# Output weights stored by column halves, a third chunk split ahead of the residual stream, and the row preparation of the second mixer placed later

## The chip, the cores and the metric

The kernel runs on the 8 cores of one Trainium2 chip. Each core computes its own output rows and no core waits for another. The metric is the device time of the slowest core, in microseconds (us); lower is better. TensorE is PE in the rows, VectorE is DVE, ScalarE is ACT, GpSimd is POOL, and SyncE is SP; SPq is SP's instruction queue, which issues the weight loads.

## What is computed

One inference step of a decoder with two layers, for 512 prompt positions and 8 samples. Each layer has three sub-layers: a SwiGLU feed-forward, a token mixer (attention and retention in layer 0, a short gated convolution in layer 1), and a second feed-forward. That makes six sub-layers, n = 0 to 5; n = 1 is the first mixer, n = 4 the second. Cut to what matters here:

```
for each sub-layer n with shift sh, scale sc and gate g from the conditioning vector:
    h = x * (1 + sc) + sh
    f = (silu(h @ w_a) * (h @ w_b)) @ w_out            # feed-forward, inner width 2816, gate 0.5 * g
        or  (b * conv3(c * u)) @ w_out,  b, c, u = split(h @ w_in)     # second mixer
    x = layernorm(4 ** 0.25 * x + g * f) * ln_g + ln_b
```

All of it is float32. Matrix products are made from three products of split operands: a matrix is split into a rounded "high" part and the remainder, the "low" part.

## The kernel before

**Rows.** Sub-layer 0 works on all 512 columns. From the output product of n = 1 on, a core holds only its own 68 rows (66 prompt rows and 2 sample slots), so each weight matrix is read once for 68 rows.

**The stream of weights.** All weights come as 166 chunks of 1 MB (128 partitions by 2048 float32), in one fixed order (`STREAM`). `AT` gives a chunk's number. SP loads chunk after chunk into 11 slots, `raw`: chunk c is issued when chunk c - 11 has been split. ACT makes the high part (`w_hi`, L1090) and DVE the low part (`w_lo = raw - w_hi`, L1320), into three sets: chunk c's high part waits until TensorE is done with chunk c - 3 (`w_used`). TensorE then runs 12 matmuls of 512 columns on it. ACT and DVE call `cut_until(last)`, which makes all splits up to that chunk. Both engines work in program order, so whatever stands ahead of a split delays it.

**Chunk numbers.** 47 to 50 are the output weights of n = 1. 51 to 83 belong to n = 2 (22 input chunks, two for each of 11 groups g, then 11 output chunks), 84 to 116 to n = 3, 117 to 128 to the input of n = 4 (six groups c0, u0, b0, c1, u1, b1), 129 to 132 to its output, 133 to 165 to n = 5.

**Output product.** An output chunk g holds 256 rows of `w_out` by all 1024 columns, so each chunk adds to both column halves (PSUM banks 4 and 5). In the last chunk the first half is finished first (`half_out`), then the second (`w_used`).

**Norm.** `norm(n)` on DVE takes each half from PSUM: times gate, plus residual, statistics (L1690 to L1692, three instructions a half). Then come the mean, the next sub-layer's row `h_row` in halves (L1697, L1705), which TensorE transposes (L1022), the split of chunk last + 2, the low part of the transposed row (L1711), and last the residual stream itself: three instructions on 68x1024 (L1715 to L1717). The last of them signals `mods_free`, on which POOL issues the eight loads of the next gate, norm and modulation rows (`load_norm`, `load_next`; `m_gate`, `m_lng`, `m_lnb`, `m_sc`, `m_sh`), in that order.

**Row preparation.** `prepare(n, step)` folds those rows into each other on DVE. Step 0 waits until all eight loads have landed (and halves the gate in a feed-forward, L1674); steps 1, 2 and 3 are one 68x1024 instruction each (L1676, L1679, L1681). In feed-forwards it runs in input groups 4 to 7. In the second mixer it runs in groups 2 to 5, so step 0 stands behind the split of chunk 124.

**Second mixer.** DVE makes `cu` (L1794) from ACT's copy `c_sb`, then `convolve(half)` (L1762 to L1778). ACT's part of it, `high_mixed` (L1284), stands ahead of its later splits. The transposes L1060 (`turn_mixed`) feed it; the output product waits for `mix_lo`.

Of the kernel before, what the change touches and what calls it, by code (L numbers as in the profile page):

```python
# [120 lines left out]

def column_positions(core):

    own = [(OWN * core - HALO + k) % SEQ for k in range(PR)]
    rest = [p for p in range(SEQ) if p not in set(own)]
    if core == NCORES - 1:
        return np.array(own + rest[-SLOTS:] + rest[:-SLOTS])
    return np.array(own + [-1] * SLOTS + rest[:-SLOTS])
# [90 lines left out]
def lay_weights(w_ffn_in, w_ffn_out, w_in_even, w_out_even, w_in_odd, w_out_odd):  # L219
# [6 lines left out]
    for c, (side, n, g, q) in enumerate(STREAM):  # L226
        if side == "in":
            k = slice(q * 512, q * 512 + 512)
            if n in FFN:
                w = w_ffn_in[n // 3, (n % 3) // 2]  # L230
                v = np.concatenate([w[k, g * GW:(g + 1) * GW], w[k, DFF + g * GW:DFF + (g + 1) * GW]], axis=1)
            elif n == EVEN:
                v = even[k, starts[EVEN_GROUPS[g]]:starts[EVEN_GROUPS[g]] + MIX]
            else:
                at = odd_start[ODD_GROUPS[g][0]] + 512 * int(ODD_GROUPS[g][1])
                v = w_in_odd[0][k, at:at + 512]
            out[c] = v.reshape(4, 128, 512).transpose(1, 0, 2).reshape(128, CHUNK)
        else:
            w = w_ffn_out[n // 3, (n % 3) // 2] if n in FFN else (w_out_even if n == EVEN else w_out_odd)[0]
            out[c] = w[g * 256:(g + 1) * 256].reshape(2, 128, D).transpose(1, 0, 2).reshape(128, CHUNK)  # L240
# [15 lines left out]
def build_step(nc, a, out):  # L256
# [7 lines left out]
    with ExitStack() as ctx:  # L264
# [420 lines left out]
        def _(pe):  # L685
# [319 lines left out]
            def out_product(n, g, left):  # L1005

                w = weights(AT["out", n, g, 0])
                final = g == (FG if n in FFN else 4) - 1
                for half in range(2):
                    for t in range(2):  # L1010
                        mm = parts(ps[0:ROWS, 4 + half, :], [v[:, 2 * g + t, :] for v in left], w(t * D + half * 512, 512),
                                   g == 0 and t == 0, final and t == 1)
                    if final and half == 0:
                        mm.then_inc(ev("half_out"), 1)
# [24 lines left out]
            for n in range(EVEN + 1, NSUB):  # L1039
                if n in FFN:  # L1040
# [7 lines left out]
                    for g in range(FG):  # L1048
                        pe.wait_ge(*late("g_lo", n, g + 1))
# [3 lines left out]
                else:  # L1053
# [15 lines left out]
                    for g in range(4):  # L1069
                        pe.wait_ge(ev("mix_lo"), 1 if g < 2 else 2)  # L1070
# [6 lines left out]
        def _(act):  # L1077
# [180 lines left out]
            high_row(EVEN + 1)  # L1258
            for n in range(EVEN + 1, NSUB):
# [46 lines left out]
                if n + 1 < NSUB:  # L1306
                    high_row(n + 1)


        @block.vector  # L1310
        def _(dve):
# [371 lines left out]

            def norm(n):

                last = AT["out", n, (FG if n in FFN else 4) - 1, 0]
                for half in range(2):
                    w = slice(half * 512, half * 512 + 512)
                    dve.wait_ge(*((ev("w_used"), last + 1) if half else (ev("half_out"), n)))
                    chain(dve.tensor_tensor(y_weighted[:, w], ps[0:ROWS, 4 + half, :], m_gate[0:ROWS, w], ALU.mult))  # L1690
                    chain(dve.scalar_tensor_tensor(own_x[:, w], own_x[:, w], ALPHA, y_weighted[:, w], ALU.mult, ALU.add))  # L1691
                    link(dve.bn_stats(stats[0:ROWS, half, :], own_x[:, w]))  # L1692
                u = mean_of(ROWS)
                if n + 1 < NSUB:
# [13 lines left out]
                    for half in range(2):  # L1708
# [3 lines left out]
                                          ).then_inc(ev("h_lo"), 1)  # L1712
                else:
# [7 lines left out]
            for g in range(4):  # L1721
# [3 lines left out]
                prepare(EVEN, g)  # L1725
            norm(EVEN)
            for n in range(EVEN + 1, NSUB):
                if n in FFN:
# [18 lines left out]
                    for g in range(FG):  # L1747
# [3 lines left out]
                        if g == 0:  # L1751
                            low_hidden(FG - 1)
                else:
# [30 lines left out]
                    for g, name in enumerate(ODD_GROUPS):  # L1784
# [3 lines left out]
                        if g >= 2:  # L1788
                            prepare(n, g - 2)
# [9 lines left out]
                    for g in range(3):  # L1799
                        c = AT["out", n, g, 0]  # L1800
                        cut_until(c + lead(c))
                norm(n)
# [62 lines left out]
```

## Time and profile before

| | us |
|---|---|
| median of 3 runs | 1163.86 |
| lowest and highest run | 1163.21, 1254.44 |
| the profiled execution | 1168.82 |
| span of its slowest core, core 6 | 1167.0 |
| spans of its other cores | 1156.7 to 1162.2 |

| engine, core 6 | busy us | share of the span |
|---|---|---|
| TensorE, matmuls | 1034.9 | 89% |
| VectorE | 728.7 | 62% |
| ScalarE | 430.7 | 37% |
| GpSimd | 61.9 | 5% |

The rows further down are of core 6. A row of the timeline gives the start of an instruction in us from the start of the span, its duration, engine, line, names of what it writes and reads, and the engine's idle time before it with what ended it. The span's stages: attention ends at about 750 us; n = 2 runs to 876 us, n = 3 to 980 us, n = 4 (the second mixer) to 1059 us, n = 5 to the end.

### The profile page before, as it was taken

Reading aid. Unit: us, or ns where it says so; the run is one execution under the profiler, and the core shown is the slowest. Engines: PE = TensorE matmul, PEld = TensorE weight load, DVE = VectorE, ACT = ScalarE, POOL = GpSimd, SP = SyncE. Lnnn points to the kernel's source line nnn. Section 1 sums busy time; section 2 is a strip of 40 time slices with the busy share of each in tenths; the row PEclk is TensorE's granted clock in tenths of the full one; section 3 lists DMA queues with packets and bytes.
Section 4 is the critical chain, followed back from the end, with each engine's and each line's share of the span. In section 5 each row is a group of like instructions: output and inputs, shape, how many; then the busy total and the mean of one; then the engine's idle time right before and its main releaser. Section 6 shows DMA issues by size and latency. Waiting matters only on the chain.

```text
span 1167.0 us, 11709 instructions; the slowest of 8 cores (1156.7 to 1167.0 us)
## 1 busy us (share of the span) xinstructions
PE 1034.9 (89%) x4721; PEld 673.7 (58%) x4721; DVE 728.7 (62%) x744; ACT 430.7 (37%) x409; POOL 61.9 (5%) x70
## 2 busy tenths in 40 slices
PE   5497999999999999958998789969989997767995
PEld 1264567866668766746785357635545564434663
DVE  0644355455553455575533575499989989589986
ACT  1212122112222122222324531347767775435773
POOL 0200000000000000027000201010001001000000
PEclk9889899999999999988999855789999998888998
DMA  7988786268883377641323815769999999967970
GB/s 230 327 308 243 257 295 257 108 229 287 294 289 139 131 290 294 168 164 44 108 109 138 294 38 190 227 233 348 337 341 313 358 343 333 329 233 231 342 282 10
DMA packets 42170, 276.98 MB, mean 237 GB/s; under 512 B 6440, under 2 KB 6824, under 8 KB 10884
## 3 DMA queue, kind: packets, MB, share of 16 engines
q1 hardware_dynamic: 38852, 261.37, 64.6%
q0 software_dynamic: 3264, 14.86, 4.1%
q8 instruction: 37, 0.61, 0.2%
q14 instruction: 17, 0.14, 0.1%
HBM read 274.76 MB, written 1.44 MB: 237 GB/s over the span
## 4 chain that ended last, share of the span: by engine, by line
PE 69%; DVE 16%; DMA 7%; ACT 4%; issue 2%; POOL 1%; SPq 1%; DVEq 0%; ACTq 0%
PE ps L690 55%; PE ps L711 6%; DVE w_lo L1320 6%; DMA ada_w<-w_ada 2%; ACT w_hi L1090 2%; DMA m_sh<-mods 2%; DMA e_lnb<-ln_b 1%; PE ps L924 1%; DMA const<-t_const 1%; PE ps L948 1%; POOL h_rows L633 1%; PE ps L735 1%; PE ps L952 1%; DMA out_k<-kf_own 1%; DVE x L1691 1%
## 5 line engine op out<-in xcount | busy, mean ns | idle before, releaser
L1320 DVE TENSOR_TENSOR w_lo<-raw,w_hi 128x2048 fp32r<-128x2048 f32 x166 | 379.1, 2290 | 284.7 <-ACT w_hi L1090 270.8
L1090 ACT ACTIVATE w_hi<-raw 128x2048 fp32r<-128x2048 f32 x166 | 317.3, 1913 | 331.3 <-PE ps L690 319.5
L690 PE MATMUL ps<-w_hi,h_hi 128*68 128x512 f32 (+1 forms) x416 | 167.0, 402 | 22.5 <-DVE w_lo L1320 19.0
L690 PE MATMUL ps<-w_hi,h_lo 128*68 128x512 f32 (+1 forms) x416 | 165.3, 397 | 0.0
L690 PE MATMUL ps<-w_lo,h_hi 128*68 128x512 f32 (+1 forms) x416 | 165.0, 397 | 0.0
L690 PE MATMUL ps<-h_hi,w_hi 128*128 128x512 f32 x384 | 159.1, 414 | 1.4 <-DVE h_lo L1359 1.4
L690 PE MATMUL ps<-h_lo,w_hi 128*128 128x512 f32 x384 | 151.4, 394 | 0.0
L690 PE MATMUL ps<-h_hi,w_lo 128*128 128x512 f32 x384 | 151.1, 393 | 0.0
L690 PEld LDWEIGHTS ps<-h_hi,w_hi 128*128 128x128 f32 x384 | 73.0, 190 | 69.5 <-issue 54.5
L690 PEld LDWEIGHTS ps<-w_hi,h_hi 128*68 128x68 f32 (+1 forms) x416 | 63.3, 152 | 57.9 <-DVE w_lo L1320 23.0
L711 PE MATMUL ps<-ada_w,cond_act 128*32 128x512 f32 x576 | 78.9, 623 | 10.2 <-DMA ada_w<-w_ada 10.2
L690 PEld LDWEIGHTS ps<-w_lo,h_hi 128*68 128x68 f32 (+1 forms) x416 | 63.0, 151 | 34.0 <-issue 1.0
L690 PEld LDWEIGHTS ps<-h_lo,w_hi 128*128 128x128 f32 x384 | 72.9, 190 | 16.6
L690 PEld LDWEIGHTS ps<-h_hi,w_lo 128*128 128x128 f32 x384 | 73.2, 191 | 13.3
L690 PEld LDWEIGHTS ps<-w_hi,h_lo 128*68 128x68 f32 (+1 forms) x416 | 63.3, 152 | 30.4 <-issue 1.0
L690 PE MATMUL ps<-w_hi,g_hi 128*128 128x512 f32 x176 | 68.6, 390 | 0.2
L690 PE MATMUL ps<-w_lo,g_hi 128*128 128x512 f32 x176 | 68.5, 389 | 0.0
L690 PE MATMUL ps<-w_hi,g_lo 128*128 128x512 f32 x176 | 68.5, 389 | 0.0
L690 PE MATMUL ps<-w_hi,hid_hi 128*68 128x512 f32 x148 | 59.9, 405 | 3.7 <-DVE w_lo L1320 3.7
L690 PE MATMUL ps<-w_hi,hid_lo 128*68 128x512 f32 x148 | 59.5, 402 | 0.0
L690 PE MATMUL ps<-w_lo,hid_hi 128*68 128x512 f32 x148 | 59.3, 401 | 0.0
L1131 ACT ACTIVATE silu_big<-ps 128x512 f32<-128x512 f32 x22 | 13.1, 598 | 97.7 <-PE ps L690 97.7
(278 smaller groups left out, 1028.3 us busy)
## 6 DMA issues: line engine op xcount, KB each, us to landing
raw<-w_all SPq DMA_DIRECT2D x166, 1024.0 KB, 12.6
ada_w<-w_ada SPq DMA_DIRECT2D x72, 1024.0 KB, 9.5
x<-x_in SPq DMA_DIRECT2D x4, 512.0 KB, 11.1
m_lng<-ln_g POOLq DMA_DIRECT2D x5, 272.0 KB, 6.7
m_lnb<-ln_b POOLq DMA_DIRECT2D x5, 272.0 KB, 9.5
m_gate<-mods POOLq DMA_DIRECT2D x5, 264.0 KB, 4.5
decay<-t_decay SPq DMA_DIRECT2D x1, 1088.0 KB, 10.4
m_sc<-mods POOLq DMA_DIRECT2D x4, 264.0 KB, 12.1
```

The lines of the kernel that those rows point to most:

```text
L633: pool.tensor_tensor(row, x[:, j, w], (e_scp if j else e_sc0)[:, w], ALU.mult).then_inc(ev("scaled"), 1)
L690: mm = pe.matmul(into, l, r, start=first and step == 0, stop=final and step == 2)
L711: mm = pe.matmul(into[32 * u:32 * u + 32, :], cond_act[:, i % 2 * 4 + u, :], ada_w[i % ADA_RING][:, u, :], start=i % 2 == 0 and (u > 0 or ...
L735: mm = pe.matmul(ps[:, 2 * (g % 2) + u, :], cst(sel), ada_sums[g % 2][:, :], start=True, stop=True)
L924: mm = pe.matmul(ps[:, 4 + h % 2, j * ROWS:(j + 1) * ROWS], kr_t[half_of(h), h // 2, j * 128:(j + 1) * 128], qr_t[half_of(h), h // 2, :], ...
L948: mm = pe.matmul(ps[0:ROWS, 6, columns], probs_t[h % 2][:, j, :], vf_tok[:, j, columns], start=j == 0, stop=j == TT - 1)
L952: pe.matmul(ps[0:ROWS, 7, columns], ret[h % 2][:, j, :], vr_tok[:, j, columns], start=j == 0, stop=False)
L1090: act.activation(w_hi[cut][:, :], raw[slot][:, :], ACT.Identity).then_inc(ev("hi_done"), 1)
L1131: act.activation(silu_big[:, u, :], ps[:, first_bank + 2 * u, :], ACT.Silu).then_inc(ev("silu"), 1)
L1320: dve.tensor_tensor(w_lo[cut][:, :], raw[slot][:, :], w_hi[cut][:, :].bitcast(F32), ALU.subtract).then_inc(ev("lo_dve"), 1)
L1691: chain(dve.scalar_tensor_tensor(own_x[:, w], own_x[:, w], ALPHA, y_weighted[:, w], ALU.mult, ALU.add))
```

## The change

Three edits.

1. **Output weights by column halves (n = 1 to 5).** A chunk now holds four blocks of 128 rows by 512 columns; all blocks of the first column half come first, then those of the second. `out_blocks(n, g)` lists the blocks of chunk g. For a feed-forward the first half is complete in the second block of chunk g = 5, for a mixer at the end of chunk g = 1. DVE's work on the first half is a function of its own, `residual_half(n, 0)`, called after the splits of output group g = 7 (feed-forward), at output group 2 (n = 1), and after the last output split (n = 4). `norm` does only the second half. The waits of TensorE before an output chunk follow the blocks: in the second mixer chunk g = 1 now needs both halves of the convolution.
2. **Norm.** DVE (and ACT, where it already stood next) splits chunk last + 3 before the three instructions of the residual stream.
3. **Second mixer.** `prepare(4, ·)` moves from input groups 2 to 5 to input groups 4 and 5 and output groups 0 and 1.

```diff
+def out_tiles(n):
+    return FT if n in FFN else KT
+def out_blocks(n, g):
+    return [divmod(4 * g + u, out_tiles(n)) for u in range(4)]
...
-            out[c] = w[g * 256:(g + 1) * 256].reshape(2, 128, D).transpose(1, 0, 2).reshape(128, CHUNK)
+            if n == 0:
+                out[c] = w[g * 256:(g + 1) * 256].reshape(2, 128, D).transpose(1, 0, 2).reshape(128, CHUNK)
+                continue
+            for u, (half, k) in enumerate(out_blocks(n, g)):
+                out[c, :, u * 512:(u + 1) * 512] = w[k * 128:(k + 1) * 128, half * 512:half * 512 + 512]
...
             def out_product(n, g, left):
-                final = g == (FG if n in FFN else 4) - 1
-                for half in range(2):
-                    for t in range(2):
-                        mm = parts(ps[0:ROWS, 4 + half, :], [v[:, 2 * g + t, :] for v in left], w(t * D + half * 512, 512),
-                                   g == 0 and t == 0, final and t == 1)
-                    if final and half == 0:
+                for u, (half, k) in enumerate(out_blocks(n, g)):
+                    mm = parts(ps[0:ROWS, 4 + half, :], [v[:, k, :] for v in left], w(u * 512, 512), k == 0, k == out_tiles(n) - 1)
+                    if half == 0 and k == out_tiles(n) - 1 and u < 3:
                         mm.then_inc(ev("half_out"), 1)
...
-                        pe.wait_ge(*late("g_lo", n, g + 1))
+                        pe.wait_ge(*late("g_lo", n, max(k for _, k in out_blocks(n, g)) // 2 + 1))
...
-                        pe.wait_ge(ev("mix_lo"), 1 if g < 2 else 2)
+                        pe.wait_ge(ev("mix_lo"), 2 if g else 1)
...
# ScalarE, after high_row(n + 1)
+                    cut_until(c + 3)
...
# VectorE
+            def residual_half(n, half):
+                w = slice(half * 512, half * 512 + 512)
+                if half:
+                    dve.wait_ge(ev("w_used"), AT["out", n, (FG if n in FFN else 4) - 1, 0] + 1)
+                elif n in FFN:
+                    dve.wait_ge(ev("half_out"), (2, 3, 5).index(n) + 1)
+                else:
+                    dve.wait_ge(ev("w_used"), AT["out", n, 1, 0] + 1)
+                rest()
+                (the three instructions of one half, as before)
...
             def norm(n):
-                for half in range(2):
-                    (wait and three instructions)
+                residual_half(n, 1)
...
                         (low part of the transposed row, both halves)
+                    cut_until(last + 3)
...
                 prepare(EVEN, g)
+                if g == 2:
+                    residual_half(EVEN, 0)
...
                         if g == 0:
                             low_hidden(FG - 1)
+                        if g == 7:
+                            residual_half(n, 0)
...
-                        if g >= 2:
-                            prepare(n, g - 2)
+                        if g >= 4:
+                            prepare(n, g - 4)
...
                     for g in range(3):
                         c = AT["out", n, g, 0]
                         cut_until(c + lead(c))
+                        if g < 2:
+                            prepare(n, g + 2)
+                    residual_half(n, 0)
                 norm(n)
```

## Rows read from the trace of the kernel before

**Rows 1.** What VectorE waited for, 750 to 1167 us: total, times, longest.
```profile
DVE w_lo L1320 <- DMA m_sh<-mods: 10.6, 1, 10.6
```

**Rows 2.** Chain that ended last, n = 3 and n = 4: start, us, what.
```profile
928.81 5.56 PE ps L690 x24
...
989.78 22.04 DMA m_sh<-mods
```

**Rows 3.** Busy time by stretch: width, engines, granted clock, DMA share, GB/s.
```profile
882.00:969.00 87.00, 86.00 (x386) 50.96 (x385) 79.84 (x58) 64.14 (x54) 4.13 (x8) 1.00 1.00 337
...
1045.00:1049.00 4.00, 3.90 (x11) 2.28 (x12) 4.00 (x2) 1.23 (x1) 0.00 (x0) 0.59 0.69 246
```

**Rows 4.** Time to landing of the two m_sh loads after norms 1, 2 and 3.
```profile
DMA to landing us min/median/max: 12.4/13.0/13.6
...
DMA to landing us min/median/max: 19.9/20.7/21.6
...
DMA to landing us min/median/max: 21.1/21.6/22.0
```

**Rows 5.** Time to landing of weight loads issued from 930 to 955 us.
```profile
DMA to landing us min/median/max: 17.6/18.4/19.6
```

**Rows 6.** Timeline of norm 3, TensorE, ScalarE and VectorE.
```profile
972.26 0.68 DVE L1690 TENSOR_TENSOR y_weighted<-ps,m_gate 68x512 f32<-68x512 f32 x1
...
973.15 0.39 PE L690 MATMUL ps<-w_lo,hid_hi 128*68 128x512 f32 x1
...
974.30 0.67 DVE L1690 TENSOR_TENSOR y_weighted<-ps,m_gate 68x512 f32<-68x512 f32 x1
...
980.85 1.90 ACT L1090 ACTIVATE w_hi<-raw 128x2048 fp32r<-128x2048 f32 x1
...
982.57 0.80 DVE L1715 TENSOR_SCALAR x<-x,moments,rstd 68x1024 f32<-68x1024 f32 x1
...
986.07 6.69 DVE L1320 TENSOR_TENSOR w_lo<-raw,w_hi 128x2048 fp32r<-128x2048 f32 x3
...
988.41 0.45 PE L690 MATMUL ps<-w_hi,h_hi 128*68 128x512 f32 x1 [0.97 <-DVE w_lo L1320]
```

**Rows 7.** Timeline of VectorE at norm 1.
```profile
763.33 1.22 DVE L1681 SCALAR_TENSOR_TENSOR m_sc<-m_sc,m_lng 68x1024 f32<-68x1024 f32 x1
```

**Rows 8.** Timeline of n = 2's output stage: low part and first matmul of chunk 83.
```profile
863.41 2.29 DVE L1320 TENSOR_TENSOR w_lo<-raw,w_hi 128x2048 fp32r<-128x2048 f32 x1 [0.46 <-ACT w_hi L1090]
...
866.76 0.40 PE L690 MATMUL ps<-w_hi,hid_hi 128*68 128x512 f32 x1
```

**Rows 9.** Timeline of n = 3 up to input group 4, POOL and VectorE.
```profile
886.05 0.51 POOL L659 DMA_DIRECT2D m_sh<-mods  x1
...
906.45 2.29 DVE L1320 TENSOR_TENSOR w_lo<-raw,w_hi 128x2048 fp32r<-128x2048 f32 x1 [0.28 <-ACT w_hi L1090]
...
909.47 0.41 DVE L1745 TENSOR_TENSOR gated<-silu_a,ps 68x256 f32<-68x256 f32 x1
```

**Rows 10.** Timeline of the second mixer, VectorE.
```profile
1024.11 0.68 DVE L1794 TENSOR_TENSOR cu<-c_sb,ps 68x512 f32<-68x512 f32 x1
...
1035.25 1.22 DVE L1681 SCALAR_TENSOR_TENSOR m_sc<-m_sc,m_lng 68x1024 f32<-68x1024 f32 x1
...
1040.86 0.44 DVE L1778 TENSOR_TENSOR hid_lo<-mixed,hid_hi 128x272 fp32r<-128x272 f32 x1 [0.50 <-ACT hid_hi L1284]
1042.66 6.70 DVE L1320 TENSOR_TENSOR w_lo<-raw,w_hi 128x2048 fp32r<-128x2048 f32 x3 [1.36 <-ACT w_hi L1090]
...
1055.14 0.20 DVE L1375 BATCH_NORM_AGGREGATE moments<-stats 68x2 f32<-68x12 f32 x1
```

**Rows 11.** Timeline of the second mixer, TensorE and ScalarE.
```profile
1005.33 0.41 PE L1060 MATMUL ps<-const,b_rows 68*128 68x68 f32 x4
...
1005.77 1.90 ACT L1090 ACTIVATE w_hi<-raw 128x2048 fp32r<-128x2048 f32 x1
...
1014.20 0.69 PE L690 MATMUL ps<-w_hi,h_hi 128*68 128x512 f32 x1 [8.46 <-DVE w_lo L1320]
```

More of the change, by code:

```diff
@@ L1307, in _ @@
                     high_row(n + 1)
+                    cut_until(c + 3)
         @block.vector
@@ L1682, in prepare @@
                     rest()
+            def residual_half(n, half):
[7 more added lines that the diff above has]
+                rest()
+                chain(dve.tensor_tensor(y_weighted[:, w], ps[0:ROWS, 4 + half, :], m_gate[0:ROWS, w], ALU.mult))
+                chain(dve.scalar_tensor_tensor(own_x[:, w], own_x[:, w], ALPHA, y_weighted[:, w], ALU.mult, ALU.add))
+                link(dve.bn_stats(stats[0:ROWS, half, :], own_x[:, w]))
             def norm(n):
                 last = AT["out", n, (FG if n in FFN else 4) - 1, 0]
-                for half in range(2):
[L1688 to L1692, printed above, removed]
+                residual_half(n, 1)
                 u = mean_of(ROWS)
```

## The prediction

> **What bounds the kernel now.** I read the busy shares of the page first, then the chain that ended last, VectorE's waits from 750 us on, the busy time by stretch, and the timelines of one norm and of the second mixer. The reader is to see three things. First, in a feed-forward TensorE is busy nearly all the time at the full clock, 86.0 of 87 us [rows 3]. There the pace is TensorE's: 24 matmuls in 5.56 us [rows 2], so 2.78 us for the 12 of a chunk, and VectorE and ScalarE are only just ahead of it. Second, around each norm TensorE stands still: its last matmul ends at 973.54 (973.15 + 0.39) and VectorE's chain has to pass before the next product, so what VectorE does there is on the path [rows 6]. Third, in the second mixer VectorE waits 10.6 us for the last modulation load [rows 1]; that load takes 22.04 us and is on the chain [rows 2], and TensorE waits 8.5 us behind it [rows 11]. Only these places can give time; the weight loads are not waited for, though the DMA engines are full [rows 3].
>
> **The column halves and the early half residual (n = 2, 3, 5).** The same 12 matmuls a chunk, the same bytes a chunk: no price in themselves. The waits before output chunks move to earlier values (`g_lo`), but all of them are met by output group 1. The first half's three instructions leave the norm. Each half takes about 2.05 us (from 972.26 to 974.30, where the second half starts) [rows 6]. Now the second half can start when TensorE ends, 973.54, instead of 974.30: a gain of 0.75 us, not 2.05, because the first half was already half hidden behind TensorE's last matmuls. At n = 5 I take 0.65. The three instructions now stand between the splits of output chunks 9 and 10. There VectorE has 0.46 us free before a split, and the low part is ready at 865.70 for a matmul at 866.76 [rows 8], so there are 1.02 us of slack once 0.04 of signalling is off. 2.05 - 0.46 - 1.02 = 0.57 us of new stall, three times: +1.7. Gains n = 2 and 5: -0.75 - 0.65 = -1.4 (n = 3 and 4 are counted in the mixer's sum below). At n = 1 VectorE is late: it prepares rows until 764.5 while TensorE ended at about 763 [rows 7], and does the same work in another order: 0. Without the slack (both covers gone) the insertion costs 2.05 each, +6.2 in all; with it fully hidden, 0.
>
> **The third chunk ahead of the residual stream.** Before, TensorE waits 0.97 us at 988.41 for chunk 119's low part, made at 986.07 after the three 68x1024 instructions (982.57 to 985.87) [rows 6]. Its high part is ready at 982.75. Now the low part runs 982.75 to 985.05, TensorE goes on at 987.45, and the stream follows until 988.35, so that chunk 120's low part comes at 988.5 to 990.8. The product of 120 wants it at 990.2 and starts at 990.85, where before it started at 991.2: gain 0.37 us, as the wait moves one chunk on. Four norms do this; for n = 1, 2 and 4, at 0.4 each: -1.2. Bounds: 0 (the wait moves whole) and 0.97.
> The price is hidden in `mods_free`: the stream ends 2.3 us later against the norm, so POOL's eight loads go out later: with 0.75 gained before it, +1.7 us against the old times, counted from TensorE's end.
>
> **n = 3, group 4.** Step 0 of the preparation stands behind the low part of chunk 95, which ends at 908.74 [rows 9]. The last load was issued at 886.05 [rows 9] and landed after 21.6 us [rows 4], at 907.6: 1.1 us of margin. Now it is issued 1.7 later and lands at 909.3, and VectorE comes 0.9 us earlier (0.75 and part of the 0.37), at 907.85: a wait of 1.45 us. I price it in full, since the group's gate product stands right behind it (909.47 before [rows 9]) and TensorE's next transposes need that. At n = 2 the load took 13.6 us instead of 21.6 [rows 4], so 9 us of margin; at n = 5 there are four loads instead of eight. Both 0.
>
> **The second mixer.** Counted from TensorE's end before norm 3.
> The loads: the last was issued at 989.78 [rows 2], now 1.7 later at 991.5; with 22.04 us it lands at 1013.55.
> VectorE's arrival: chunk 124's product ended at about 1005.2, just ahead of the transposes [rows 11], now at 1004.1 (less 0.75 and 0.37). ScalarE's `c_sb` and the high part of 127 follow as before, 1.12 earlier, 1004.65 to 1006.55 [rows 11]. TensorE does the eight transposes (0.5 us, so far hidden in the stall), then chunk 125 at 1004.6 to 1007.5. High part of 128 to 1009.45, low part to 1011.8. There step 0 now stands: it waits until 1013.55, 1.7 us. `cu` follows at 1013.55 instead of 1024.11 [rows 10]: -10.55.
> From there the order is as before: one preparation step (then step 3, now step 1, the same 1.22 us [rows 10]), the second convolution, `hid_lo` done at 1030.75, low part of 131 at 1032.1 to 1034.4. Chunk 130's product now waits for the second half of the convolution and starts at 1030.8. After the pause ahead of chunk 131 the clock was granted at 0.59, between the levels of 1.2 and 2.4 GHz and near the lower [rows 3]; if chunk 130 runs wholly at the lower level it takes twice 2.78, and 130 to 132 end at 1030.8 + 5.56 + 5.56 = 1041.9. VectorE is later still: from 1034.4 two preparation steps of 1.15 net, two splits of 2.23 net (6.70 for three [rows 10]) and the first half's 2.05, until 1043.2. That covers TensorE's slower chunk by 1.3 us. The second half ends at 1045.3 instead of 1055.14 [rows 10]: -9.85, with norm 3's gains in it. Bounds: -8.6 if TensorE's end came 1.3 us later than that cover, -11.5 with no wait for the load.
>
> **Sum.** +1.7 - 1.4 - 1.2 + 1.45 - 9.85 = -9.3 us. The profiled execution took 1168.82 us for a span of 1167.0; its span would be 1157.7. The median of the runs is 1163.86, 5 us under the profiled one; the edits lie in stages of fixed pace, so I take the same 9.3 off it: 1154.5 us.
>
> **A rule weighed.** How long the loads take is the unknown that matters. The rows show 13.6 us after norm 1 and 21.6 and 22.0 after norms 2 and 3 [rows 4]; later weight loads take about 18 us each [rows 5]. At 337 GB/s [rows 3] a chunk's 1.049 MB take 3.1 us, so one more weight load ahead could cost POOL's loads 3 us, and by this bound the sum would be 1160.5. I take 0 more, because the two loads under the full stream differ by only 0.4 us. The Trainium skill, DMA: Bandwidth & Descriptors, "Queues, rings and completion order", says that each DMA engine takes turns between the queues that have work for it. By that rule a weight load issued earlier in SP's queue does not push back POOL's loads, and the sum stays at 1154.5.
>
> **Rivals.**
> (A) The forecast, loads as slow as before: 1154.5. Chance 0.5.
> (B) The loads land in time, because they meet less weight traffic: the waits of 1.45 and 1.7 us vanish, 1151.4, and 1149.7 if the early half is hidden too. For it: 13.6 us at norm 1 [rows 4]; against: the DMA engines are full in both places. 0.25.
> (C) Slower than before: the loads land later, since SP now issues one more weight load ahead of them at each norm. Each us of lateness counts in n = 3 and in n = 4, so twice; at 4.7 us more (a landing after 26.5 us) nothing is gained, at 7 us it is 1168.5. One more weight load is worth 3.1 us, thus 1160.5: 0.15 up to the break-even, 0.03 past it. Slower by 2% would need 16 us.
> (D) The weight stream becomes the bound, and what the norms and the mixer give is lost in waits for it: no gain, 1163.9. At 3.1 us a chunk it is slower than TensorE's 2.78, so the lead shrinks through a feed-forward and recovers at a norm. Chunk c is issued when c - 11 is split, 11 x 2.78 = 30.6 us before the same point of its own split; less 4.3 us for the split itself that is 26.3, and it lands after 18.4 us [rows 5]: a lead of 8 us late in n = 3. The norms' gains before the mixer are under 3 us, so a lead is left. 0.04. The Trainium skill, DMA: Bandwidth & Descriptors, "Specifications", gives a core about 358 GB/s of HBM; an estimate from it is 2.93 us a chunk, so by it too the stream is slower than TensorE and this rival's way is open.
> (E) The mixer gives more than the stall, since the clock stays high and VectorE's order relaxes behind it: faster by 2%, under 1140.6. The stall is 10.6 us in all [rows 1], so little speaks for it. 0.03.
>
> **Range and chances.** From 1147 to 1163, 8 in 10: B with the early half hidden (1149.7) and C at one weight load more (1160.5), each widened by 2.5 us, half of the 5 us by which the profiled execution and the median differ. Two per cent, about what a measurement of this kernel can tell from no change, is 23 us: faster 0.03, slower 0.02, within 0.95.
>
> **What the profile would show.** Right: VectorE's wait for the m_sh load in n = 4 falls from 10.6 to about 1.7 us and one of about 1.4 us appears in n = 3; the second half residual starts as TensorE ends; TensorE waits for chunk 120's low part, not 119's; small waits of 0.6 us at output chunk 10; chunk 130's first matmul behind `hid_lo`; VectorE's first half residual of n = 4 after TensorE's end or just at it. Wrong: a landing under 19 or over 25 us, weight loads waited for by ScalarE outside the mixer, or TensorE ending the mixer later than VectorE's row of work.

## The result and the profile after

| | median, us | runs, us | profiled run, us | its span, us |
|---|---|---|---|---|
| before, in the same comparison | 1164.91 | 1163.21 to 1176.9, and 1254.44 | 1168.82 | 1167.0 |
| changed | 1157.35 | 1155.6 to 1159.4 | 1155.6 | 1153.8 (cores 1142.1 to 1153.8) |

The medians lie 7.6 us apart. The ratio is 0.9925 with a 95% interval of 0.9899 to 0.9951, which is 8.7 us (5.7 to 11.8), within the 2% that I called the same. The forecast was 9.3 us. Executions in which some cores show a lower granted clock and take over 1.5% longer, as the one of 1254.44 us, are left out of the ratios.

The time before the first of these stages, 734 to 752 us, differs by over 10 us between cores and executions, and the change doesn't touch it. So I read everything from here on by stages. A stage runs from the first product of one sub-layer's first weight chunk to that of the next (n5: to the last matmul; tail: from there to the end of the span), taken from the start times of TensorE's instructions and averaged over the eight cores.

| us | n1 (its output stage) | n2 | n3 | n4 (mixer) | n5 | tail | sum |
|---|---|---|---|---|---|---|---|
| before | 21.05 | 103.79 | 103.87 | 79.12 | 95.58 | 12.38 | 415.80 |
| changed | 21.52 | 103.74 | 105.34 | 69.77 | 96.30 | 11.69 | 408.37 |
| difference | +0.47 | -0.04 | +1.48 | -9.35 | +0.72 | -0.69 | -7.43 |
| forecast | 0 | -0.58 | +0.87 | -9.1 | +0.17 | -0.65 | -9.3 |

The stages account for 7.4 of the 7.6 us. The forecast row is the prediction's sum laid out by stage; what misses is spread over n2, n3 and n5, and n1. Two cores raise the 79.12 of n4 before (80.2 on core 1; 80.9 on core 5, where the `m_sh` load took 23.7 us). By medians of the cores n4 went from 78.65 to 69.58, by 9.1.

TensorE stays the busiest engine. The page's busy time:

```profile
PE 1040.5 (90%) x4721; PEld 673.5 (58%) x4721; DVE 728.9 (63%) x744; ACT 430.9 (37%) x409; POOL 61.6 (5%) x70
```

What VectorE waited for, 744 to 1154 us (total, times, longest). The single wait of 10.6 us [rows 1] has become two, one in n = 3 (`m_gate`) and one in the mixer (`cu`). The rows are of core 7, the slowest. Over the eight cores the first is 1.3 to 1.9 us, 1.5 on the mean; the second is 1.3 to 3.0 us on seven cores, and on core 1 the load had landed.

```profile
DVE w_lo L1333 <- ACT w_hi L1101: 26.6, 67, 1.4
DVE y_weighted L1707 <- PE ps L704: 5.0, 3, 3.1
...
DVE m_gate L1687 <- DMA m_sh<-mods: 1.9, 1, 1.9
DVE cu L1821 <- DMA m_sh<-mods: 1.6, 1, 1.6
```

What TensorE waited for in the same stretch:

```profile
PE ps L1071 <- ACT b_rows L1310: 6.4, 1, 6.4
PE ps L1047 <- DVE gated L1770: 4.0, 8, 1.8
PE ps L704 <- DVE hid_lo L1805: 2.5, 1, 2.5
PE ps L704 <- DVE w_lo L1333: 1.5, 4, 0.4
```

The chain that ended last still runs through the last load after a norm, now twice (start, us, what), against once in [rows 2]:

```profile
882.64 22.33 DMA m_sh<-mods
...
988.17 21.92 DMA m_sh<-mods
```

The time to landing of the `m_sh` loads after norms 2 and 3 answers to [rows 4]. The longest time of each pair is that of the last load:

```profile
DMA to landing us min/median/max: 21.6/21.9/22.3
...
DMA to landing us min/median/max: 20.6/21.3/21.9
```

VectorE in n = 2's output stage and norm 2 (start, us, instruction). The first half residual is now at 857.11, the norm begins with the second half at 864.59, and the third chunk's low part at 873.08 stands ahead of the residual stream at 875.29 and of the fourth chunk's low part at 878.64, behind which the gate product waits:

```profile
857.11 0.68 DVE L1707 TENSOR_TENSOR y_weighted<-ps,m_gate 68x512 f32<-68x512 f32 x1
...
859.16 4.47 DVE L1333 TENSOR_TENSOR w_lo<-raw,w_hi 128x2048 fp32r<-128x2048 f32 x2
...
864.59 0.69 DVE L1707 TENSOR_TENSOR y_weighted<-ps,m_gate 68x512 f32<-68x512 f32 x1 [0.96 <-PE ps L704]
...
873.08 2.29 DVE L1333 TENSOR_TENSOR w_lo<-raw,w_hi 128x2048 fp32r<-128x2048 f32 x1
...
875.29 0.80 DVE L1738 TENSOR_SCALAR x<-x,moments,rstd 68x1024 f32<-68x1024 f32 x1
...
878.64 2.29 DVE L1333 TENSOR_TENSOR w_lo<-raw,w_hi 128x2048 fp32r<-128x2048 f32 x1
...
880.85 0.41 DVE L1770 TENSOR_TENSOR gated<-silu_a,ps 68x256 f32<-68x256 f32 x1
```

VectorE in n = 3, group 4, the place of [rows 9]. The low part of chunk 95 ends at 902.88, the preparation waits until 904.99, and the gate product stands right behind:

```profile
900.59 2.29 DVE L1333 TENSOR_TENSOR w_lo<-raw,w_hi 128x2048 fp32r<-128x2048 f32 x1 [0.26 <-ACT w_hi L1101]
...
904.99 0.69 DVE L1687 TENSOR_SCALAR m_gate<-m_gate 68x1024 f32<-68x1024 f32 x1 [1.90 <-DMA m_sh<-mods]
905.60 0.41 DVE L1770 TENSOR_TENSOR gated<-silu_a,ps 68x256 f32<-68x256 f32 x1
```

VectorE in the second mixer, the place of [rows 10]. After the wait at 1010.11 come the two halves of the convolution (`hid_lo` of the second at 1026.73), three splits with a preparation step between each two of them (the rows leave out two splits), and the two halves of the residual back to back:

```profile
1010.11 0.69 DVE L1821 TENSOR_TENSOR cu<-c_sb,ps 68x512 f32<-68x512 f32 x1 [1.60 <-DMA m_sh<-mods]
...
1026.73 0.44 DVE L1805 TENSOR_TENSOR hid_lo<-mixed,hid_hi 128x272 fp32r<-128x272 f32 x1 [0.49 <-ACT hid_hi L1296]
1028.53 2.29 DVE L1333 TENSOR_TENSOR w_lo<-raw,w_hi 128x2048 fp32r<-128x2048 f32 x1 [1.36 <-ACT w_hi L1101]
1030.74 1.21 DVE L1692 TENSOR_TENSOR m_sh<-m_sh,y_weighted 68x1024 f32<-68x1024 f32 x1
...
1034.08 1.21 DVE L1694 SCALAR_TENSOR_TENSOR m_sc<-m_sc,m_lng 68x1024 f32<-68x1024 f32 x1
...
1037.53 0.68 DVE L1707 TENSOR_TENSOR y_weighted<-ps,m_gate 68x512 f32<-68x512 f32 x1
...
1041.93 0.20 DVE L1388 BATCH_NORM_AGGREGATE moments<-stats 68x2 f32<-68x12 f32 x1
```

TensorE's last matmul there starts at 1036.94, so it ends at 1037.34 and VectorE's first half starts 0.2 us later. The second half, which could start there too, starts 2.4 us after TensorE's end (1039.76): here VectorE sets the end of the stage.

### The profile page after: what moved, and what is told of

It reads as the page before. It is cut to its first block, busy times and chain, and to the rows that moved or that the text cites. A ratio compares the mean times of both kernels' runs of the same rounds, so it can differ in the third digit from the quotient of the medians.

```text
span 1153.8 us, 11717 instructions; the slowest of 8 cores (1142.1 to 1153.8 us)
## 1 busy us (share of the span) xinstructions
PE 1040.5 (90%) x4721; PEld 673.5 (58%) x4721; DVE 728.9 (63%) x744; ACT 430.9 (37%) x409; POOL 61.6 (5%) x70
## 4 chain that ended last, share of the span: by engine, by line
PE 67%; DVE 15%; DMA 9%; ACT 4%; issue 2%; POOL 1%; SPq 1%; DVEq 0%; ACTq 0%
PE ps L704 52%; PE ps L725 6%; DVE w_lo L1333 5%; DMA m_sh<-mods 4%; ACT w_hi L1101 2%; DMA ada_w<-w_ada 2%; DMA e_lnb<-ln_b 1%; PE ps L1013 1%; PE ps L938 1%; DMA m_lnb<-ln_b 1%; PE ps L749 1%; PE ps L962 1%; DMA const<-t_const 1%; PE ps L966 1%; PE ps L734 1%
## 5 line engine op out<-in xcount | busy, mean ns | idle before, releaser
L704 PEld LDWEIGHTS ps<-w_hi,h_hi 128*68 128x68 f32 (+1 forms) x416 | 62.8, 151 | 44.9 <-DVE w_lo L1333 10.4
L725 PE MATMUL ps<-ada_w,cond_act 128*32 128x512 f32 x576 | 81.8, 647 | 5.7 <-DMA ada_w<-w_ada 5.7
```

The costliest lines, as they stand in the source:

```text
L704: mm = pe.matmul(into, l, r, start=first and step == 0, stop=final and step == 2)
L725: mm = pe.matmul(into[32 * u:32 * u + 32, :], cond_act[:, i % 2 * 4 + u, :], ada_w[i % ADA_RING][:, u, :], start=i % 2 == 0 and (u > 0 or ...
```

## The experiments

The theory: almost all of the gain is the two steps of row preparation moved in the mixer; the halves give 0.7 us at a norm and take 0.5 us at output chunk 10; the third chunk ahead of the residual stream only delays the loads. The rivals: the halves or the third chunk bring a part of the gain themselves, or the loads come late for another reason than their issue.

**One part of the change at a time.** The mixer's preparation alone, in the kernel before:

```diff
-                        if g >= 2:
-                            prepare(n, g - 2)
+                        if g >= 4:
+                            prepare(n, g - 4)
...
                     for g in range(3):
                         c = AT["out", n, g, 0]
                         cut_until(c + lead(c))
+                        if g < 2:
+                            prepare(n, g + 2)
```

> The kernel before with only the third edit: the row preparation of the second mixer at input groups 4 and 5 and output groups 0 and 1. Stages are counted from the first product of the n = 1 output to the first product of n = 2 (n1), and so on to the last matmul (n5) and the span's end (tail); before, mean of 8 cores: n1 21.05, n2 103.79, n3 103.87, n4 79.12, n5 95.58, tail 12.39 us. My theory: the stall on the last modulation load was the whole gain, and without the other edits that load goes out 1.7 us earlier and has landed (22 us after its issue) when VectorE comes to step 0, so n4 falls by 10.4 to 68.7 and all other stages stay: about 1153.5 us. Rival 1 (the stall turns into a wait at the end of the mixer, where VectorE now prepares rows): n4 falls by less than 8. Rival 2 (the three edits need each other): under 5 us of gain.

The column halves alone: the changed kernel without `cut_until(last + 3)` in the norm (and without ScalarE's `cut_until(c + 3)`), and with the mixer's preparation where it was before.

> The kernel before with only the first edit: output weights by column halves and the first half's residual at output group 7. Theory: n1 grows by 0.4 (one chain of waits more in a queue that is late), n2 and n3 by +0.53 (split of the last output chunk late) and -0.70 (norm) = -0.2 each, n4 by -1.7 (norm 3's 0.7, and 1.0 at the mixer's end, where the third and fourth output chunk no longer wait for ScalarE), n5 by +0.53, tail by -0.7: about 1.8 us faster, 1162. Rival: the insertion at group 7 is hidden and n5 stays at 95.6: 3.4 us faster. Other rival: chunk 130's wait for the second half of the convolution costs n4 two us or more: no gain.

The third chunk alone, in the kernel before (VectorE's part of the edit only):

```diff
                         ... ).then_inc(ev("h_lo"), 1)
+                    cut_until(last + 3)
```

> The kernel before with only the second edit: the third next chunk split ahead of the residual stream. Theory: the loads that wait for the stream go out 2.3 us later; n3 grows by 1.3 (the margin of 1.1 us at input group 4 is gone) and n4 by 2.3 (the stall on the load ends that much later), n2 and n5 do not change, because the fourth chunk's product also waits for the first gate product, which VectorE makes after one more split: about 3.5 us slower, 1167.5. Rival (my forecast's term): n2 and n5 fall by 0.4 each, 2.7 us slower. Other rival: the edit is free, and the loads land at the same time: 0.4 to 1.6 us faster.

The change without the third chunk (ScalarE's `cut_until(c + 3)` stays):

```diff
-                    cut_until(last + 3)
```

> The changed kernel without its second edit, so that the residual stream comes before the third chunk's split again. The changed kernel has n1 21.52, n2 103.75, n3 105.34, n4 69.77, n5 96.30, tail 11.70 us. Theory: the loads go out 2.3 us earlier, so n3's new wait of 1.9 us vanishes (n3 103.7) and so does the mixer's of 1.6 (n4 68.6, after 0.4 lost at its entry); n2 and n5 stay: 2.7 us faster than the changed kernel, about 1154.5. Rival (the third chunk ahead gives 0.4 at each norm and the loads' landing does not follow their issue): 1.6 us slower than the changed kernel.

| | median, us | ratio to before [95%] | n1 | n2 | n3 | n4 | n5 | tail | sum |
|---|---|---|---|---|---|---|---|---|---|
| mixer only | 1155.03 | 0.9905 [0.988, 0.993] | 21.18 | 103.78 | 103.87 | 67.97 | 95.59 | 12.32 | 404.7 |
| halves only | 1165.91 | 1.0004 [0.999, 1.0017] | 21.66 | 103.73 | 103.79 | 77.96 | 96.24 | 11.69 | 415.09 |
| third only | 1170.36 | 1.0036 [1.0019, 1.0052] | 21.29 | 103.79 | 105.42 | 81.91 | 95.56 | 12.37 | 420.33 |
| without the third | 1155.80 | 0.9909 [0.9885, 0.9932] | 21.88 | 103.74 | 103.87 | 68.15 | 96.30 | 11.69 | 405.63 |

(For "mixer only", n4, n5 and the sum are medians of the cores, not means, since two of its cores took 107.5 us for n5; the same medians before are 78.65, 95.58 and 415.3, and without the third chunk 68.15, 96.27 and 405.4.)

The mixer edit alone takes 10.6 us out by stages, 10.7 of it in n4, more than the whole change. The halves alone take 0.7 us out by stages (1.8 had been expected), and the runs don't tell that from nothing. On top of the mixer edit they bring nothing at all (404.7 against 405.4 by medians, most of it in n1): in the mixer both halves now stand back to back behind TensorE's end, and n2 and n3 give nothing either, since the 0.7 of the norm is what the insertion costs. The third chunk alone costs 4.5 us by stages (3.5 had been expected), and its waits on VectorE show how: one appears in n = 3 and the mixer's grows from 10.6 [rows 1] to 13.8 us.

```profile
DVE w_lo L1320 <- DMA m_sh<-mods: 13.8, 1, 13.8
...
DVE m_gate L1674 <- DMA m_sh<-mods: 1.2, 1, 1.2
```

Taken out of the changed kernel, it gives 2.7 us back (408.37 to 405.63), and VectorE no longer waits for an `m_sh` load in either place, on any core. The only load that it still waits for is `m_lnb`, in n1:

```profile
DVE w_lo L1333 <- ACT w_hi L1101: 27.9, 70, 1.4
...
DVE w_lo L1333 <- DMA m_lnb<-ln_b: 4.5, 1, 4.5
```

The last `m_sh` load after norms 2 and 3 took 21.3 and 22.1 us before, 22.0 and 22.2 in the changed kernel, 21.5 and 22.1 with the third chunk alone, 21.8 and 21.8 without it (means of the cores). So the loads are late by as much as they are issued late, to within 0.7 us after norm 2 and 0.1 after norm 3. Counted from n = 3's first product, the last of them is issued after 9.6 us before and without the third chunk, and after 12.1 us with it. In n = 3 the low part of chunk 95 ended 1.43 us after the landing before, and ends 1.73 us ahead of it in the changed kernel, 0.89 after it without the third chunk.

**Where the third chunk's gain in a feed-forward went.** In n = 2, 3 and 5 the product of the fourth chunk starts 10.9 us after the stage's first product (median of the cores) before, in the changed kernel, with the third chunk alone and without it: the 0.4 us never came. Two rivals: the first group's transposes, which TensorE does ahead of the fourth chunk and which need VectorE's gate product, take it; or the lower clock of the first product does. The transposes put behind the fourth chunk tell them apart:

```diff
-                            if q == 0 and g:
+                            if g and q == (1 if g == 1 else 0):
                                 turn_hidden(n, g - 1)
```

> The changed kernel, with TensorE's transposes of the first hidden group moved from between chunks last + 3 and last + 4 to behind last + 4, in every feed-forward. In both kernels the product of the fourth chunk after a norm (54, 136) starts 10.91 us after the first one's. My theory: in the kernel before it starts there because the third chunk starts at 7.99 and takes 2.92; in the changed kernel because it stands behind those transposes, which wait for the first gate product, which VectorE makes after the fourth chunk's low part (10.36 + 0.33 + 0.2). So it should now start at 10.4 to 10.6, and n2 and n5 fall by 0.3 to 0.5 each (103.7 to 103.4, 96.3 to 95.9). Rival: the lower clock of the first product sets it, since that takes 4.3 to 5.2 us: the start stays at 10.9 and nothing is gained. Second rival: it starts earlier and the gain is given back by the next chunks, n2 and n5 unchanged.

A second run has the feed-forwards' preparation two groups later, to take away the wait in n = 3:

```diff
-                        if 4 <= g < 8:
-                            prepare(n, g - 4)
+                        if 6 <= g < 10:
+                            prepare(n, g - 6)
```

> The changed kernel, with the row preparation of the feed-forwards in input groups 6 to 9 instead of 4 to 7. Theory: n3's wait of 1.9 us for the load is gone and no other takes its place, n3 105.3 to 103.8; n2 and n5 unchanged: 1.5 us faster than the changed kernel. Rival: the stall was only what kept n3's weight lead alive, and chunks are waited for later in n3, no gain.

A third spreads the early half's three instructions over three output chunks (`residual_half` gets the number of the instruction to make):

```diff
-                        if g == 7:
-                            residual_half(n, 0)
+                        if 6 <= g < 9:
+                            residual_half(n, 0, (g - 6,))
```

> The changed kernel, with the three instructions of the first half's residual spread over output groups 6, 7 and 8, one behind the splits of each. Each takes 0.7 us; VectorE has 0.46 free a chunk and 1.02 of slack. Theory: the new stall of 0.53 us at the last output chunk is gone, so n2, n3 and n5 fall by 0.5 to 0.6 each, the norms keep their 0.7: 1.6 us faster than the changed kernel. Rival: the slack does not recover between the three, and a part of the stall (0.1 to 0.3) stays each time.

And a fourth has the mixer's preparation behind the convolutions:

```diff
-                        if g >= 4:
-                            prepare(n, g - 4)
...
                                 convolve(0)
+                                prepare(n, 0)
+                                prepare(n, 1)
                     convolve(1)
+                    prepare(n, 2)
...
-                        if g < 2:
-                            prepare(n, g + 2)
+                        if g == 0:
+                            prepare(n, 3)
```

> The changed kernel, with the second mixer's row preparation placed where VectorE waits for ScalarE: steps 0 and 1 behind the first convolution half, step 2 behind the second, step 3 after the first output split. Theory: the wait of 1.6 us for the load goes (it has landed by then), steps 1 and 2 (1.15 us each) lie in pauses of 1.36 us, and VectorE reaches the norm earlier by 1.6 + 1.15 + 1.15 = 3.9 us: n4 69.8 to 65.9. Rival: TensorE bounds the mixer's end, as chunks 129 and 130 run at the lower clock: n4 to 67.

| the change and | median, us | ratio to before [95%] | n1 | n2 | n3 | n4 | n5 | sum |
|---|---|---|---|---|---|---|---|---|
| transposes later | 1160.56 | 0.9935 [0.9903, 0.9968] | 21.35 | 103.61 | 105.19 | 70.48 | 96.09 | 408.41 |
| n = 3's preparation later | 1159.18 (one run) | too few runs | 21.71 | 103.70 | 103.96 | 70.23 | 96.22 | 407.51 |
| early half spread | 1157.62 | 0.9921 [0.9889, 0.9952] | 21.38 | 103.21 | 104.82 | 69.72 | 95.70 | 406.51 |
| mixer's preparation behind | 1154.69 | 0.9896 [0.9865, 0.9928] | 21.28 | 103.76 | 105.23 | 65.54 | 96.25 | 403.76 |

With the transposes later, the fourth chunk's product in n = 5 starts 10.41 us after the first one (1061.12 - 1050.71), with the transposes behind it. TensorE:

```profile
1050.71 0.68 PE L1013 MATMUL ps<-w_hi,h_hi 128*68 128x512 f32 x1
...
1061.12 0.45 PE L704 MATMUL ps<-w_hi,h_hi 128*68 128x512 f32 x1 [0.28 <-DVE w_lo L1333]
...
1063.93 0.29 PE L1047 MATMUL ps<-const,gated 68*128 68x68 f32 x2
```

So the transposes took it on this core. In n = 3 the fourth chunk starts after 10.4 us on all eight cores. In n = 2 and 5 it starts after 10.4 to 11.0: it is late on cores whose first product ran slowly (up to 5.2 us), where the third chunk starts after 7.8 to 8.3 us and the fourth 2.8 us behind it. There the other rival holds. The stages keep 0.13, 0.15 and 0.21 us in n2, n3 and n5: in n = 3 chunk 94 is still 0.3 us ahead, and the wait for the load takes that back at chunk 95. The median of the runs shows nothing. (n4, whose code is the same in the first three of these, lies between 69.7 and 70.5 us: it hangs on a load's landing, and a difference of half a us there says nothing.)

With n = 3's preparation two groups later VectorE waits for no load in n = 3, and the stage falls by 1.38 us, to what it was before. Only the mixer's wait is left; it is 0.7 us on the core shown, the slowest, and 2.2 us on the mean of the eight cores:

```profile
DVE cu L1821 <- DMA m_sh<-mods: 0.7, 1, 0.7
```

Spread out, the early half costs nothing: n2, n3 and n5 fall by 0.53, 0.52 and 0.60 us. VectorE puts each of its instructions into the slack before a split:

```profile
857.30 0.68 DVE L1710 TENSOR_TENSOR y_weighted<-ps,m_gate 68x512 f32<-68x512 f32 x1
...
860.10 0.68 DVE L1713 SCALAR_TENSOR_TENSOR x<-x,y_weighted 68x512 f32<-68x512 f32 x1
...
862.90 0.68 DVE L1716 BATCH_NORM_STATS2 stats<-x 68x6 f32<-68x512 f32 x1
```

In the mixer, the preparation behind the convolutions ends both the wait for the load and a part of the row of work that ends the stage: n4 falls by 4.2 us, to 65.54, and lies between 65.50 and 65.65 on all cores. `cu` no longer waits, and step 2 lies where VectorE used to wait 1.36 us for ScalarE, of which 0.23 is left:

```profile
1015.42 0.68 DVE L1819 TENSOR_TENSOR cu<-c_sb,ps 68x512 f32<-68x512 f32 x1
...
1031.27 1.21 DVE L1692 TENSOR_TENSOR m_sh<-m_sh,y_weighted 68x1024 f32<-68x1024 f32 x1
1032.71 2.29 DVE L1333 TENSOR_TENSOR w_lo<-raw,w_hi 128x2048 fp32r<-128x2048 f32 x1 [0.23 <-ACT w_hi L1101]
```

**The best version.** All four edits together on the changed kernel; and, to price the third chunk once nothing waits for the loads, the change without the third chunk with the spread half and the mixer's order.

> The changed kernel with all four placements together: first hidden group's transposes behind the fourth chunk, feed-forward row preparation in input groups 6 to 9, the first half's residual spread over output groups 6 to 8, and the mixer's preparation in VectorE's pauses. If the four add up as they stood alone (0.3 in n2, n3 and n5 each at most, 1.35 in n3, 0.55 in n2, n3 and n5 each, 4.2 in n4): n2 103.0, n3 103.2, n4 65.5, n5 95.4, from the n = 1 output to the end 401.2 us instead of 408.4, a median of about 1150. Rival (they share slack, so the spread residual and the later preparation stall each other): 403 to 404.

> The changed kernel without its second edit, with the spread residual and the mixer's preparation in the pauses. It asks whether the third chunk ahead is worth anything once nothing waits for the loads. Theory: it gives 0.4 at the mixer's entry and, with the transposes moved, 0.3 at n2, n3 and n5, so this kernel is 0.9 to 1.3 us slower than the one with all four: n2 103.2, n3 103.3, n4 65.9, n5 95.7, together 402.2. Rival: the later loads still cost something, and this one is as fast or faster.

| | median, us | ratio to before [95%] | n1 | n2 | n3 | n4 | n5 | sum |
|---|---|---|---|---|---|---|---|---|
| all four | 1150.12 | 0.9853 [0.981, 0.9897] | 21.52 | 102.93 | 103.10 | 65.53 | 95.41 | 400.19 |
| two, without the third | 1152.02 | 0.9884 [0.9839, 0.9929] | 21.46 | 103.21 | 103.27 | 65.89 | 95.75 | 401.29 |

The edits add up: 408.37 less 4.2 (mixer), 1.65 (spread), 1.4 (n = 3) and 0.5 (transposes) is 400.6, and 400.19 was measured. (With n1 and the tail of the changed kernel the stages expected for the two add up to 400.3 and 401.3, and not to the 401.2 and 402.2 that stand there.) The version with all four is 15.5 us under the kernel before (its median in that comparison was 1165.59). The two differ by 1.1 us by stages and by 1.9 in the median; since their intervals overlap, the stages carry the comparison. The third chunk ahead of the stream, with the transposes behind the fourth, is worth 1.1 us there, in n2, n3, n4 and n5 (0.28, 0.17, 0.36, 0.34); the pair also differs by n = 3's preparation, which has no wait left to remove without the third chunk.

## Why the prediction came out as it did

**The mixer, right in its mechanism and nearly in size.** Forecast: a wait of 1.7 us for the load, 1.60 measured on core 7; TensorE's chunk 130 starts behind `hid_lo`, 2.5 us measured; VectorE's row of work ends the stage. n4 fell by 9.35, forecast 9.1 (and 9.1 by medians of the cores). The slower chunk after the pause took 1.8 us more than 3 x 2.78 for chunks 130 to 132 (1027.22 to 1037.34), less than the 2.8 that I took as the most, and stayed under VectorE's end. The "mixer only" run shows what the other two edits cost in this stage: alone the edit gives 10.7 us in n4.

**The halves, right.** The second half starts as TensorE ends: the norm's gap, from the end of TensorE's last matmul to the start of the next product, went from 6.72 to 6.02 us, 0.70 against 0.75 forecast; 0.69 in the tail, 0.65 forecast. The insertion costs 0.53 us (a gap of 0.37 beside the 0.16 by which a chunk's start normally overlaps), 0.57 forecast. TensorE in n = 3:

```profile
967.27 0.42 PE L704 MATMUL ps<-w_hi,hid_hi 128*68 128x512 f32 x1 [0.37 <-DVE w_lo L1333]
```

The spread version confirms the size by removing it (0.53, 0.52 and 0.60 us).

**The load in n = 3, right.** A wait of 1.90 us on core 7 and 1.5 on the mean of the cores, 1.45 forecast; chunk 95's product comes 1.56 us later after that of chunk 84, and the run with the preparation two groups later gets 1.38 us back.

**The step that failed: "for n = 1, 2 and 4, at 0.4 each: -1.2".** I worked the gain out at norm 3 and it holds there: chunk 120 starts 10.57 us after chunk 117 instead of 10.95, and TensorE waits 0.38 us for chunk 120's low part, not for 119's. I then carried it to three norms whose next stage isn't a mixer. In a feed-forward the fourth chunk's product was not held by its low part. Before, the wait was for the third chunk's low part, and the fourth followed 2.92 us behind it. Now the third's wait is gone, but the first group's transposes stand ahead of the fourth. They need the gate product, and that is behind the fourth chunk's low part on VectorE (878.64 + 2.29, then `gated` at 880.85). TensorE at the entry of n = 3, third and fourth chunk, in the kernel before:

```profile
884.39 0.45 PE L690 MATMUL ps<-w_hi,h_hi 128*68 128x512 f32 x1
...
887.22 0.29 PE L1036 MATMUL ps<-const,gated 68*128 68x68 f32 x2
887.31 0.43 PE L690 MATMUL ps<-w_hi,h_hi 128*68 128x512 f32 x1
```

and in the changed kernel:

```profile
881.32 0.34 PE L1047 MATMUL ps<-const,gated 68*128 68x68 f32 x2 [0.62 <-DVE gated L1770]
881.47 0.43 PE L704 MATMUL ps<-w_hi,h_hi 128*68 128x512 f32 x1
```

So the wait moved whole, which was my lower bound, 0. The gain was 0 in n2, n3 and n5, and with it 1.2 of the missing 1.9 us are explained.

**Smaller misses.** n1 was forecast at 0 and came out at +0.47. The same instructions in another order cost about 0.3 us there, in pauses between the dependent instructions of VectorE; what made the rest wasn't tried. n2 and n3 each hold about 0.1 us that no step has, and n5 about 0.2; the sum of n2 is -0.70 + 0.53 + 0.1 = -0.07 against -0.04 measured, of n3 -0.70 + 0.53 + 1.56 + 0.1 = +1.49 against +1.48. The source of these stays open.

**What the prediction misread.** It says that the weight loads are not waited for. That holds for the places on its path, but in the trace before ScalarE waited for one in the mixer on five cores (3.4 us on core 6, ahead of the norm and harmless; 12.0 and 13.2 on cores 1 and 5, most of it while VectorE stood in its own wait). One of its signs of being wrong, a weight load waited for outside the mixer, also showed: 2.1 and 2.2 us at the entry of n = 3 on cores 1 and 4. It cost nothing, since n3 takes 105.4 and 105.3 us there against a mean of 105.34, and core 5 shows the same wait (2.3 us) before. Two of its figures are off by its own times: the residual stream ends 2.5 us later (988.35 - 985.87), not 2.3, as its +1.7 needs (2.4 measured, at the issue of the last load), and (C) at one more weight load is 1154.5 + 6.2 = 1160.7, not 1160.5.

**The rivals.** (A) happened, short of the failed step. (B), loads faster: no; 21.3 and 22.1 us became 22.0 and 22.2. The early half hidden: only when spread. (C), loads slower by one more weight load, 3.1 us: no. The 0.7 us more after norm 2 and 0.1 after norm 3 are the whole of it. An issue later by some 2 us, and one more weight load ahead, left the time to landing where it was, to within that. The Trainium skill, DMA: Bandwidth & Descriptors, "Queues, rings and completion order", says that each DMA engine takes turns between the queues that have work for it; by that rule the weight queue's depth doesn't count for POOL's loads, and the trace agrees (22.0 and 22.2 us, where (C)'s 3.1 us more would have made 24 to 25). (D), the weight stream as the bound: no. In the changed kernel ScalarE's longest wait for a weight load in the stages is 2.2 us, on any core, and the version with all four edits takes another 8.2 us out. (E): no; n4 held to VectorE's row of work. But more was there than I thought: the same stage reaches 65.54 with the preparation behind the convolutions, because then the steps lie where VectorE waits for others.

So the change as a whole is the mixer edit (415.3 to 404.7), the halves on top of it (to 405.6), and the third chunk (to 408.4). Its delayed loads cost 1.5 us in n = 3 and 1.6 in n4, the 0.4 gained at norm 3 already taken off; n1 happened to be 0.4 shorter in that run. The change without it is faster by stages; its median, 1155.80, was taken in another comparison than 1157.35 and the intervals overlap.

## What to carry to other kernels

When an instruction moves ahead on one engine, list two things before pricing it: what its followers release (here eight loads, the last of which lands 22 us after its issue whether issued earlier or later, so that a delay arrives nearly whole where they are waited for), and what stands on the other engines between the wait removed and the next one (here transposes behind a gate product). A gain worked out at one boundary holds only for boundaries with the same work behind them. Small dependent instructions put together in front of a deadline cost their sum less the slack once; here, one at a time and each in its own slack, they cost nothing. And a wait seen on the slowest core is one of eight: look at the others before giving its size.

## What the runs showed of the hardware

Under the full weight stream the last `m_sh` load takes 21.3 to 22.2 us on the mean of the cores, in the four kernels compared and after either norm, though their issue moved by about 2 us; after norm 1 it took 13.2 to 14.3 us. That is not what one load needs by itself. The eight go out on one queue within 4 us and land one after another: in the changed kernel after norm 2 the first two, `m_gate`, after 7.7 and 8.8 us, the last two, `m_sh`, after 21.6 and 22.3, although the last is one of three that carry only 8 KB. That fits a time to landing set by what stands ahead in the queue. No run shows it: an order with `m_sh` earlier, or fewer bytes, was not tried. The `m_gate` pair:

```profile
DMA to landing us min/median/max: 7.7/8.3/8.8
```

The first product after a norm's pause runs slower: 4.0 to 5.2 us by core, from its start to that of the second, instead of 2.8. In n = 5's entry on the core shown the granted clock is 0.50, the lower of the two levels (1.2 of 2.4 GHz), after TensorE had stood still for 6.5 us. Width, engines, granted clock, DMA share, GB/s:

```profile
1043.00:1047.00 4.00, 2.44 (x11) 1.72 (x12) 3.94 (x4) 1.37 (x3) 0.00 (x0) 0.50 0.10 43
```

At n = 4's entry a matmul of the first chunk takes 0.63 to 0.68 us, one of the second 0.39:

```profile
976.25 0.68 PE L1013 MATMUL ps<-w_hi,h_hi 128*68 128x512 f32 x1
976.72 0.63 PE L1013 MATMUL ps<-w_lo,h_hi 128*68 128x512 f32 x1
...
980.73 0.39 PE L1013 MATMUL ps<-w_hi,h_hi 128*68 128x512 f32 x1
```

Yet n2 lies at 103.6 to 103.8 us in every kernel without the spread half, on the mean of the cores. The traces show why: in the kernel before, the third chunk starts 7.99 to 8.13 us after n = 2's first product on all eight cores, whether that first product took 4.0 or 5.2 us, since VectorE's low part comes then. Where VectorE's row of work no longer sets the start, as with the transposes moved, the slow product shows (10.8 to 11.0 us for the fourth chunk in n = 5 instead of 10.4).
